# A gated DeltaNet layer on eight cores: R as a turned R^T, two buffers for fp32 states, late v turned in the first head, another order of half tiles

**Profiler page.** One profiled execution on the slowest core, in us unless ns is written; L12 is line 12 of the kernel. 1 busy time (PEld: TensorE's weight loads), 2 busy tenths in 40 slices (PEclk: granted clock), 3 DMA queues, 4 the chain that ended last, 5 costly groups with the idle time before them and its releaser, 6 DMA issues.

```text
span 1197.3 us, 22016 instructions; the slowest of 8 cores (1186.6 to 1197.9 us)
## 1 busy us (share of the span) xinstructions
PE 1058.4 (88%) x8134; PEld 547.2 (46%) x8134; DVE 620.9 (52%) x1071; ACT 494.5 (41%) x711; POOL 101.1 (8%) x210
## 2 busy tenths in 40 slices
PE   1399999999999678989898888989799999999996
PEld 0144444444444354646464554646344444444442
DVE  6411211123788476888788887878447521111123
ACT  3421111123898655656575565657310531111121
POOL 2100000000000111112020211111000000000000
PEclk9999999999999779899899989899999999999998
DMA  8998796442430314050523415040847367730002
GB/s 199 166 171 144 132 155 106 73 106 106 71 71 1 42 38 89 17 101 16 97 40 77 83 34 97 18 82 16 150 117 173 62 110 139 134 67 1 1 36 105
DMA packets 31878, 103.05 MB, mean 86 GB/s; under 512 B 5984, under 2 KB 15712, under 8 KB 24224
## 3 DMA queue, kind: packets, MB, share of 16 engines
q0 software_dynamic: 15840, 79.90, 38.4%
q1 hardware_dynamic: 15936, 21.76, 5.4%
HBM read 168.57 MB, written 12.58 MB: 151 GB/s over the span
## 4 chain that ended last, share of the span: by engine, by line
PE 71%; DVE 9%; ACT 8%; issue 7%; DMA 5%; SPq 0%; DVEq 0%; ACTq 0%; POOL 0%; POOLq 0%
PE ps L404 25%; PE ps L446 13%; PE ps L583 12%; PE ps L389 2%; PE ps L758 2%; PE ps L804 2%; DMA t_ring<-w_ada 2%; PE ps L641 2%; PE ps L649 2%; DMA t_xT<-xT 2%; PE ps L631 1%; PE ps L480 1%; DVE t_scr L1243 1%; DMA sb<-t_arena 1%; ACT t_arena L1004 1%
## 5 line engine op out<-in xcount | busy, mean ns | idle before, releaser
L404 PE MATMUL ps<-t_uT,t_ring 128*128 128x512 bf16 x1408 | 306.4, 380 | 5.2 <-ACT t_uT L862 4.7
L404 PEld LDWEIGHTS ps<-t_uT,t_ring 128*128 128x128 bf16 x1408 | 138.1, 98 | 171.9 <-issue 8.1
L583 PE MATMUL ps<-t_uT,t_ring 128*128 128x512 bf16 x736 | 190.1, 405 | 14.0 <-ACT t_xT L974 4.4
L1164 DVE TENSOR_TENSOR t_arena<-t_scrb,ps 128x1024 bf16<-128x1024 bf16 x38 | 46.4, 1221 | 218.4 <-PE ps L404 218.4
L446 PE MATMUL ps<-t_arena 128*128 128x512 bf16 x704 | 156.3, 379 | 0.0
L875 ACT ACTIVATE t_scrb<-ps 128x1024 bf16<-128x1024 f32 x38 | 38.9, 1024 | 222.5 <-PE ps L404 222.5
L583 PEld LDWEIGHTS ps<-t_uT,t_ring 128*128 128x128 bf16 x736 | 70.1, 102 | 97.6 <-issue 39.2
L822 ACT ACTIVATE t_scrb<-t_xT 128x512 bf16<-128x512 f32 x64 | 39.3, 627 | 180.5 <-DVE t_xT L1118 156.8
L1118 DVE SCALAR_TENSOR_TENSOR t_xT<-ps,t_modx,t_xT 128x512 f32<-128x512 f32 x48 | 36.0, 750 | 137.9 <-PE ps L446 124.7
L446 PEld LDWEIGHTS ps<-t_arena 128*128 128x128 bf16 x704 | 68.7, 98 | 82.5
L480 PE MATMUL ps<-t_uT,t_ring 128*128 128x512 bf16 x384 | 88.7, 384 | 1.2 <-ACT t_uT L835 0.9
(11 more groups left out here) (218 smaller groups left out, 1442.6 us busy)
## 6 DMA issues: line engine op xcount, KB each, us to landing
t_ring<-w_gu POOLq DMA_DIRECT2D x22, 1024.0 KB, 10.0
t_ring<-w_ada POOLq DMA_DIRECT2D x17, 1024.0 KB, 11.8
t_arena<-w_down POOLq DMA_DIRECT2D x16, 704.0 KB, 13.8
t_ring<-w_cxab POOLq DMA_DIRECT2D x8, 1024.0 KB, 16.0
t_ring<-w_qkv POOLq DMA_DIRECT2D x6, 1024.0 KB, 9.9
t_xT<-xT SPq DMA_DIRECT2D x8, 512.0 KB, 16.7
x_s<-t_xT SPq DMA_DIRECT2D x8, 512.0 KB, 2.6
t_ring<-w_zg POOLq DMA_DIRECT2D x8, 512.0 KB, 7.1
```

Source lines behind the costliest of these rows:

```text
L404: i = e.matmul(ps, lhsT=r[:, o:o + 128], rhs=uT[:, c, half * 512:(half + 1) * 512], start=(c == 0), stop=(c == 7))
L583: m_ = e.matmul(b, lhsT=r[:, part * 1024 + c * 128:part * 1024 + (c + 1) * 128], rhs=uT[:, c, cols], start=(c == 0), stop=(c == 7))
L1164: e.tensor_tensor(out=hT[:, ft, :], in0=scrb[ft % 2][:], in1=gu_pair(2 * ft + 1)[:], op=ALU.mult).then_inc(*hm.up((l, ft)))
```

**Old kernel.**

- median of 3 runs: 1201.01 us (1199.89 to 1202.34)
- profiled execution, its own time: 1200.0 us
- span of its slowest core: 1197.9 us (cores: 1186.6 to 1197.9)
- TensorE, VectorE, ScalarE, GpSimd busy: 88%, 52%, 41%, 8% of the span
- VectorE masking the first merge level from PSUM (L1327): 1.17 us each
- window of one head, 569 to 623 us: TensorE 47.5, VectorE 44.2, ScalarE 32.7 us busy, clock 0.94

**Computes.**

```python
P = u @ w_in                     # projections B, C, x_a, q, k, v, z, g_A, g_B, and rows a, b
yA = W_a(B * conv3(C * x_a))
qkv = silu(conv3(qkv)); q, k = l2norm(q) * 128 ** -0.5, l2norm(k)      # 8 heads of 128
# per head and direction (forward, backward), chunks of the sequence:
decay = exp(where(incl, gc_i - gc_j, -inf))
lower = where(strict, (k * beta) @ k.T * decay, 0)
u, w = solve_triangular(lower + I, [v * beta, k * beta * exp(gc)])
a_intra = where(incl, q @ k.T * decay, 0)
for each chunk:                  # scan, state S in fp32 at the outputs
    v_new = u_i - w_i @ S
    o_i = (q_i * exp(gc)) @ S + a_i @ v_new
    S = S * g_last + k_dec_i.T @ v_new
yB = W_dn(rmsnorm_head(o_fwd + o_bwd) * silu(z))
x += gate2 * W_o(sigmoid(g_A) * yA + sigmoid(g_B) * yB)
```

**Modification.** R of level 0 was a TensorE product of `Yh` with the identity in fp32, masked by VectorE. It becomes the turn of the masked `RT`, in bf16 through PSUM, copied by ScalarE; both masks of `RT` now stand ahead of X1 and the "a" products in VectorE's list. `So32` gets a second buffer with store counters of its own. Values v of heads 5 to 7 are turned inside head 0, and row turn 0 moves into the qkv loop. The fills from Z0 on move one place ahead: Z0 stands before the turn, Z1 ahead of merge level 1, B1 in level 6; between u and w TensorE runs the two channel sums of the output norm, which stood behind w.

```diff
+        So32b = sb("So32b", [128, 2, 128], F32)
-        So32 = carve(512, F32).rearrange("p (d n) -> p d n", d=2)
+        So32 = [carve(512, F32).rearrange("p (d n) -> p d n", d=2), So32b[:]]
...
-            for name in ("T", "C0", "X0", "C1", "X1", "H0", "H1", "H2", "H3", "Z0", "Z1", "G0", "G1", "A0", "D", "A1", "B0", "B1"):
+            for name in ("T", "C0", "X0", "C1", "X1", "H0", "H1", "Z0", "H2", "H3", "Z1", "G0", "G1", "A0", "A1", "D", "B0", "B1"):
...
 TensorE, qkv loop and its end
-                if i == 22:
-                    row_turn(1)
-            row_turn(0)
-            for h in (5, 6, 7):
-                v_turn(h)
+                if i >= 22:
+                    row_turn(23 - i)
...
 TensorE, level 0
+            def first_r(h):
+                for d in range(2):
+                    q.wait_ge(*ya_dve.at((h, d, "rt")))
+                    q.wait_ge(*dx_act.at((h, d, 1, "a")))
+                    for t in range(8):
+                        i = e.transpose(bank(2 + d).bitcast(BF16)[:, t * 128:(t + 1) * 128], RT[d][:, t, :], identb)
+                    i.then_inc(*m_mm.up((h, d, 0)))
...
-                        if lv == 0:
-                            i = e.matmul(pst[d][:, t * 128:(t + 1) * 128], lhsT=Yh[d][:, t, :], rhs=identb, start=True, stop=True)
...
 TensorE, solve
-                fill(h, "B1")
+                if h > 0:
+                    out_norm(h - 1)
...
 TensorE, the heads
+                if h == 0:
+                    v_turn(5)
...
+                    if h == 0:
+                        v_turn(6 + g)
...
-                merge_m(h, 0)
+                if h > 0:
+                    fill(h, "Z0")
+                first_r(h)
                 fill(h, "H2")
                 fill(h, "H3")
                 if h > 0:
-                    fill(h, "Z0")
+                    fill(h, "Z1")
...
-                    name = ("Z1", "G0", "G1", "A0", "A1", "B0")[lv - 1]
+                    name = ("G0", "G1", "A0", "A1", "B0", "B1")[lv - 1]
...
                 solve(h)
-                if h > 0:
-                    out_norm(h - 1)
...
 ScalarE
+            def first_r(h):
+                for d in range(2):
+                    q.wait_ge(*m_mm.at((h, d, 0)))
+                    e.activation(out=flat(Rm[d]), in_=bank(2 + d).bitcast(BF16), func=AF.Identity).then_inc(*r_act.up((h, d, 0)))
...
                 fill(h, "H0")
                 fill(h, "H1")
+                if h > 0:
+                    fill(h, "Z0")
+                first_r(h)
                 for lv in range(1, 7):
                     if lv == 1:
                         fill(h, "H2")
                         fill(h, "H3")
...
-                    name = ("Z0", "Z1", "G0", "G1", "A0", "A1")[lv - 1]
-                    if h > 0 or name[0] == "A":
-                        fill(h, name)
+                    if lv < 6:
+                        name = ("Z1", "G0", "G1", "A0", "A1")[lv - 1]
+                        if h > 0 or name[0] == "A":
+                            fill(h, name)
...
 VectorE
-                        e.tensor_tensor(out=Rm[d], in0=t8(pst[d]), in1=over(merge[d][0], 8), op=ALU.mult).then_inc(*m_dve.up((h, d, 0)))
...
-                        if k > 0:
-                            q.wait_ge(*st_state[d].at(k - 1))
+                        if k > 1:
+                            q.wait_ge(*st_state[d][k % 2].at(k - 2))
...
-                    fill(h, ("X0", "X1")[g])
-                    y_and_a(h, g, "a")
-                    y_hat(h, g)
+                        fill(h, "X0")
+                        y_and_a(h, g, "a")
+                        y_hat(h, g)
+                    else:
+                        y_hat(h, g)
+                        first_rt(h)
+                        fill(h, "X1")
+                        y_and_a(h, g, "a")
                     if h > 0:
                         scan_os(h - 1, g)
-                merge_m(h, 0)
-                first_rt(h, 1)
...
                 fill(h, "B0")
+                fill(h, "B1")
                 u_out(h)
-                fill(h, "B1")
                 w_out(h)
```

More of the change, by code:

```diff
@@ L244, in half_of @@
             return slice(n * 512, n * 512 + 512), slice(n * 4, n * 4 + 4)
-        sqb = [scrb[0][:], scrb[1][:], flat(ktok), zs]
+        sqb = [flat(ktok), scrb[0][:], scrb[1][:], zs]
         def tail_pair(n):
@@ L260, in build_nc @@
         ld_s0 = [sig(f"state_in{i}") for i in range(2)]
-        st_state = [sig(f"state_out{i}") for i in range(2)]
+        st_state = [[sig(f"state_out{d}_{i}") for i in range(2)] for d in range(2)]
         st_y = sig("y_out")
@@ L614, in exponent @@
                             i.then_inc(*dx_mm.up((h, d, g, a)))
+            def first_r(h):
[5 more added lines that the diff above has]
+                    i.then_inc(*m_mm.up((h, d, 0)))
             def merge_m(h, lv):
                 for d in range(2):
-                    if lv == 0:
-                        q.wait_ge(*ya_dve.at((h, d, 1, "yh")))
+                    q.wait_ge(*r_act.at((h, d, lv - 1)))
+                    if lv == 1:
                         q.wait_ge(*ya_dve.at((h, 1, 1, "a")))
[L622 to L626, removed]
                     for t in range(8):
-                        if lv == 0:
-                            i = e.matmul(pst[d][:, t * 128:(t + 1) * 128], lhsT=Yh[d][:, t, :], rhs=identb, start=True, stop=True)
-                        else:
-                            i = e.matmul(bank(2 * d + lv % 2)[:, t * 64:(t + 1) * 64], lhsT=Yh[d][:, t, :], rhs=blocks1(Rm[d], t, MERGE[lv], d), start=True, stop=True)
+                        i = e.matmul(bank(2 * d + lv % 2)[:, t * 64:(t + 1) * 64], lhsT=Yh[d][:, t, :], rhs=blocks1(Rm[d], t, MERGE[lv], d), start=True, stop=True)
                     i.then_inc(*m_mm.up((h, d, lv)))
@@ L650, in merge_r, with out_norm @@
                     i.then_inc(*rt_mm.up((h, d, lv)))
+            def out_norm(h):
+                q.wait_ge(*ho_act.at((h, "sq")))
+                for half in range(2):
+                    i = e.matmul(bank(6 + half), lhsT=onesb, rhs=scrb[1][:, half * 512:(half + 1) * 512], start=True, stop=True)
+                i.then_inc(*ho_mm.up(h))
             def solve(h):
@@ L703, in scan_os @@
                 i.then_inc(*sc_o.up((h, n)))
[L705 to L709, removed]
             q.wait_ge(*ld_c[5].at(0))
@@ L951, in _ @@
                     row_out(1)
-            row_out(0)
-            for h in (5, 6, 7):
-                v_out(h)
+                    row_out(0)
             def fill(h, name):
@@ L961, in fill @@
                 if name == "T":
+                    if h == 0:
+                        q.wait_ge(*vt_mm.at(4))
                     if h > 0:
@@ L1048, in _ @@
                 fill(h, "T")
+                if h == 0:
+                    v_out(5)
                 for g in range(2):
                     exponent(h, g, "y")
+                    if h == 0:
+                        v_out(6 + g)
                     exponent(h, g, "a")
@@ L1315, in y_hat, with first_rt @@
                     e.tensor_tensor(out=Yh[d][:, t, :], in0=Yh[d][:, t, :], in1=over(identb, 4), op=ALU.add).then_inc(*ya_dve.up((h, d, g, "yh")))
-            def first_rt(h, d):
-                q.wait_ge(*ya_dve.at((h, d, 1, "yh")))
-                e.tensor_tensor(out=RT[d], in0=Yh[d], in1=over(merge[1 - d][0], 8), op=ALU.mult).then_inc(*ya_dve.up((h, d, "rt")))
+            def first_rt(h):
+                for d in range(2):
+                    q.wait_ge(*ya_dve.at((h, d, 1, "yh")))
+                    e.tensor_tensor(out=RT[d], in0=Yh[d], in1=over(merge[1 - d][0], 8), op=ALU.mult).then_inc(*ya_dve.up((h, d, "rt")))
             def merge_m(h, lv):
+                b = MERGE[lv]
                 for d in range(2):
-                    if lv == 0 and d == 0:
-                        first_rt(h, 0)
                     q.wait_ge(*m_mm.at((h, d, lv)))
-                    if lv == 0:
-                        e.tensor_tensor(out=Rm[d], in0=t8(pst[d]), in1=over(merge[d][0], 8), op=ALU.mult).then_inc(*m_dve.up((h, d, 0)))
[L1328 to L1333, removed]
+                    if lv == 1:
+                        q.wait_ge(*aside.at((h, d, 1)))
+                    e.tensor_tensor(out=blocks(Mh[d], b, d), in0=bank(2 * d + lv % 2).rearrange("p (t n b) -> p t n b", t=8, b=b),
+                                    in1=blocks(over(merge[d][lv], 8), b, d), op=ALU.mult).then_inc(*m_dve.up((h, d, lv)))
             def u_out(h):
@@ L1358, in scan_os @@
                         k = h * 4 + n // 2
-                        if k > 0:
-                            q.wait_ge(*st_state[d].at(k - 1))
-                        e.scalar_tensor_tensor(out=So32[:, d, :], in0=cur, scalar=gl, in1=ps, op0=ALU.mult, op1=ALU.add).then_inc(*s_out.up((d, k)))
+                        if k > 1:
+                            q.wait_ge(*st_state[d][k % 2].at(k - 2))
```

(8 more changed lines are left out.)

**Predicted.** TensorE was taken to set the pace, about 54 us a head. Per head +2.2, +2.0 and about -0.5 us gave +26 us over seven heads; with -7 us of savings, 1220 us was predicted, range 1198 to 1238 us.

**After the run.** Run time went up by 3.2%.

The changed kernel took 1240.61 us (median, 1238.66 to 1242.56) against 1201.67 us before: ratio 1.0321, 95% interval 1.0298 to 1.0343. It is slower, by about 39 us. In some executions one half of the chip's cores shows a lower granted clock and the kernel takes 5 to 12% longer; such executions are left out of the times and ratios here.

A forecast was written before the change was run, and what follows sets the result against it.

The forecast's parts named there:

- z's first half tile queues ScalarE badly: Before merge level 1: from the first z half tile's end, ScalarE's two table loads, silu, two R copies and exp take 5.8 us.
- +2.2 us: At the first merge, per head: the bank for the second z half tile is free near 648.0, against 645.8 before.
- +2.0 us for the wait between u and w: Per head: TensorE has two channel sums instead of a half tile, while VectorE does two products ahead of u's copy.
- -0.5 us in the levels: In the merge levels, per head: less waiting gives back about 0.5 us.
- -7 us forecast: Savings: late v inside head 0 about 4 us, second state buffer most of a 5.2 us wait, plus the first head's merge.

**Why the prediction named the cause but not the size.**

The main cause of the slowdown is the new order of the half tiles. With that order alone put back, and the turned R, the second state buffer and the late turns of v kept, the kernel took 1193.1 us, 0.5% less than before the change; with the new order, 1240.6 us. A head became 7.6 us longer, in two places above all. At the first merge it is 4.9 us: the second z half tile waits 3.37 us for ScalarE and then runs at half the granted clock, as the first one did before and still does (3.57 and 3.2 to 3.5 us instead of 1.89). Between u and w, left without a half tile, it is 2.0 us.

1. *Right: z's first half tile queues ScalarE badly.* The prediction summed 5.8 us from the end of that half tile to the start of the second one: silu's table, silu, two copies of R, exp's table, exp. The trace has 5.86 us in a typical head. The causes are two rules of the kernel's own. Fills share two PSUM banks, so the second z half tile takes the bank of H2 (a spread decay) and waits for H2's exp. And ScalarE works its list in order, so H2's exp stands behind Z0's silu and the copies. Putting Z0 behind H3 again, and nothing else, took the kernel to 1215.9 us, 3.5 us a head less; leaving out the silu, and so both table loads, took it to 1214.6 us.

2. *The step that failed: "+2.2 us" at the first merge, summed at the full clock.* The prediction let the first z half tile end near 642.2 on the old trace's clock and the second start at 648.0, and put nothing down for a slower half tile. The chain between them was right, but the first ran 3.45 us at half the granted clock, so that the second started 1.6 us later (649.64 on that clock), and then took 3.57 us itself instead of 1.89. That is 3.3 us in this head. In the mean of heads 1 to 6 the stretch from X1 to level 1 grew by 4.9 us instead of 2.2. The difference of 2.7 us is smaller than 3.3, in part because the prediction was worked out on the shortest of the old heads, in which that stretch is 1.0 us under the mean. The old trace showed the warning: TensorE idles 1.75 and 0.73 us there, and the half tile behind took 3.23 us at a granted clock of 0.57. The prediction quoted that row for the kernel before and took full speed for the kernel after, though it had just summed a longer wait. The test is direct: 14 products that nobody reads, put into the 3.37 us wait, brought the second half tile to 1.89 us in all seven heads and the first in five, at a granted clock of 1.00, and took the kernel from 1240.6 to 1220.0 us, 3.4 us a head, with the chain on ScalarE as long as before. With them the stretch from X1 to level 1 is 1.7 us longer than before the change, near the forecast 2.2.

3. *Right: +2.0 us for the wait between u and w.* TensorE waited 2.16 us there in most heads, with 0.43 to 0.60 before. With the half tile that left the place counted, the end of a head costs 1.96 us more. Putting that half tile back and leaving level 6 without one shortened a head by 0.95 us, but only 0.3 of that at its end, since level 6 then stands bare.

4. *Wrong sign: -0.5 us in the levels.* TensorE waited 1.0 us in level 3 of each head in the changed kernel (6.9 us in seven heads; 0.50 in the head read before). With everything one place ahead, sigmoid's table load (1.28 us) now stands in front of the copies of level 2, on which level 3 waits. In the mean the levels cost 0.45 us more instead of 0.5 less. The start of the head, for which nothing was put down, costs 0.3 us more.

5. *The savings were there: -7 us forecast, 10.5 found.* VectorE's waits of 5.2 and 2.3 us for stores in the last scan are gone. From head 7's w to the output projection it is 75.8 us instead of 82.9; the six traced kernels with two state buffers have 75.8 to 75.9 us there, and the one with the new order and a single buffer 79.7. No run changed the buffer alone. Up to head 1 the changed kernel was 2.6 us ahead on the core read, and 5.5 in the run with the old order; on the core read, the turn of k in head 0 came at 407.3 us, against 403.1 to 406.3 on the other seven, so part of it was lost ahead of the heads.

So the sum was 7 x 3.7 - 7 = +19 us, and the spans differ by 7 x 7.63 - 10.5 = +43 us. Of the 3.9 us a head that were missing, 2.7 lie at the first merge (4.9 against 2.2), 1.0 in the levels and 0.3 ahead of X1; between u and w nothing was missing. That the 2.7 us are the clock's rests on the run with the added products.

The copies of R are part of it: the order alone, in the old kernel without the turned R, took 1225.6 us. That is 4.1 to 4.7 us a head, against 6.6 to 6.7 us on top of the turned R. The difference of 2.0 to 2.5 us is about what two copies take in the chain (1.94 us). With Z0 behind H3 a head is still 57.8 us, and 54.6 with the whole old order; of these 3.2 us, 2.0 are the bare place between u and w. What stays open is why the first z half tile runs at the full clock in some heads and not in others.

The Trainium skill's page "ScalarE: Activation LUTs" (section "Table sets: the hidden batching unit") advises calling functions of one table set together; the trace agrees, with a load at each of exp to silu and silu back to exp (1.28 us each). Its section "What ACT_TABLE_LOAD costs" puts a switch at about 2.66 us with a drain of 1.38 us; here the switch back to exp took 1.30 us, from the copies' end at 667.62 to exp's start at 668.92, and the measurement decides.

**What to carry to other kernels.**

Before a product is put ahead of a wait to fill it, follow its result: which engine evicts it, what stands behind that eviction in the same in-order list, and whose buffer waits for that. Filling a wait of 1.75 us made one of 3.37 us here, because the eviction carried two table loads, one to silu and one back to exp. And where a forecast leaves a stretch in which TensorE waits, take the products behind it from rows at the lower clock as well, and give both sums.

**What was not expected of the hardware.**

Added work made the kernel faster by about 20 us, or 1.4%: 14 products of 128x512 in a wait of 3.37 us, where nothing needed them, kept the granted clock at 1.00 (2.4 GHz) in the stretch behind, instead of 0.50 (1.2 GHz).

The same wait does not always end at the same clock. Shortly ahead of the first z half tile TensorE waits about 1.5 to 1.6 us, in the changed kernel with the added products and without; without them the half tile behind took 3.2 to 3.5 us in seven of seven heads, and with them, though they come some 4 us later, 1.9 us in five of seven. With the last half tile put back between u and w it took anything from 1.90 to 3.54 us. No run here shows what decides it.

A store of 64 KB can take long: in the last scan before the change, while two loads of 1 MB of weights were issued, the states' stores took 7.1 and 7.8 us to land (medians of two each; 1.5 and 1.6 us over the whole run), and VectorE waited 5.2 us for one. No run here shows that the loads are the reason.
